# The first modulation of a two-layer decoder, computed in slabs of 256 columns

### What is the reference?

```python
c_act = jax.nn.silu(c)
ada = c_act @ w_ada[0] + b_ada[0]                 # 1024 x 6144 weights
sh1, sc1, g1, sh2, sc2, g2 = jnp.split(ada, 6, axis=-1)
h = rms_norm(x, norm_mix_gain[0]) * (1 + sc1) + sh1
proj = h @ ret_w_in                               # q, k, v, g of the retention layer
q, k = rotary(q, positions), rotary(k, positions)
```

### What was edited?

The shift and scale columns of the first modulation come in four slabs of 256 columns each (two feature tiles). For slab 0 TensorE multiplies both halves with c_act; for slabs 1 to 3 it multiplies the scale half, and VectorE sums the shift half. x is turned token tile by token tile, its root mean squares are made for two tiles at a time, and the normed x is stored in xr. The first two units run with the feature tiles in the outer loop, so that a feature tile of h is used for both units as soon as it is there; the slabs stand between the tiles. The angles of the rotary come after all eight feature tiles, and their sines after the evacuation of the first two units. What follows the first body is unchanged. The diff, cut to its core (renumbered counts and dropped names are left out):

```diff
+        ada_part = low_tiles[:, 1, HALF:S].rearrange("p (a n) -> p a n", n=2 * P)
+        slab_m, slab_s = (t[:, 0:4, :].rearrange("p (w a) (b n) -> p w (a b) n", w=2, n=2 * P) for t in (misc, stage))
+        slabs = (slab_h[:], slab_m, slab_s, slab_m)
...
-                sp.wait_ge(ada_acc_done, chunk * 8 + (k - 9))
+                if isinstance(chunk, int) and chunk == 2 and k < 2:
+                    sp.wait_ge(columns_full, 4)
+                else:
+                    sp.wait_ge(ada_acc_done, chunk * 8 + (k - 17))
...
-            sp.wait_ge(stage_dma[5], 16)
-            for n in range(2):
-                sp.dma_start(ada_first[:, 4 * n:4 * n + 4, :],
-                             in_w(w_ada[0])[:, 4 * n:4 * n + 4, 0:D]).then_inc(ada_first_loaded[n], 16)
+            def load_slab(g, w):
+                sp.dma_start(slabs[g][:, w], in_w(w_ada[0])[:, :, w * D + g * 256:w * D + g * 256 + 256])\
+                  .then_inc(slab_loaded[g % 3 + g // 3][w], 16)
+            sp.wait_ge(stage_dma[4], 16)
             sp.wait_ge(mean_ready, 1)
             load_pair(0, 0, in_pair(ret_w_in, 0), first=True)
-            for n, (k0, k1) in enumerate(ADA_PIECES):
-                sp.dma_start(ada_first[:, KT + k0:KT + k1, :],
-                             in_w(w_ada[0])[:, k0:k1, D:2 * D]).then_inc(ada_first_loaded[2 + n], 16)
-            sp.wait_ge(a_full, KT)
-            sp.wait_ge(sq_ready, 8)
+            for g in range(2):
+                load_slab(g, 0)
+                load_slab(g, 1)
+            sp.wait_ge(a_full, 4)
+            sp.wait_ge(sq_ready, 4)
+            load_slab(2, 0)
+            load_slab(2, 1)
+            sp.wait_ge(a_full, 7)
+            sp.wait_ge(sq_ready, 7)
             load_pair(1, 1, in_pair(ret_w_in, 256), first=True)
+            sp.wait_ge(columns_full, 2)
+            load_slab(3, 0)
+            load_slab(3, 1)
             def body(p, srcs, chunk, w_a, col_a):
...
                     for k in range(4 * j, 4 * j + 4):
                         ada_load(chunk, k, w_a, col_a)
-            with sp.Fori(0, 3) as i:
+            body(W_QK, [in_pair(ret_w_in, 512 + 256 * j) for j in range(2)], 2, w_ada[0], 2048)
+            with sp.Fori(1, 3) as i:
                 body(i * 2 + W_QK, [in_pair(ret_w_in, i * 512 + 512 + 256 * j) for j in range(2)],
...
+            log_and_exp()
             def x_square(t):
                 act.wait_ge(stage_dma[t], 16)
                 if t >= 2:
                     act.wait_ge(sq_ready, t - 1)
-                nc.scalar.activation(squared[:, t % 2, :], xin[t], ACT.Square, accum_out=x_sums[:, t:t + 1])\
+                nc.scalar.activation(x_dump[:, t % 2, :], xin[t], ACT.Square, accum_out=x_sums[:, t:t + 1])\
                   .then_inc(sq_ready, 1)
-            for t in range(6):
-                x_square(t)
-            for f in range(KT):
-                act.wait_ge(a_full, f + 1)
-                nc.scalar.activation(xT[:, f, :], pair[f % 2], ACT.Copy).then_inc(a_free, 1)
-            for t in (6, 7):
-                x_square(t)
+            def x_root(j):
+                cols = slice(2 * j, 2 * j + 2)
+                act.wait_ge(sq_ready, 2 * j + 2)
+                nc.scalar.activation(x_rstd[:, cols], x_sums[:, cols], ACT.Ln, scale=1.0 / D, bias=EPS)\
+                  .then_inc(var_ready, 1)
+                act.wait_ge(var_ready, j + 1)
+                nc.scalar.activation(x_rstd[:, cols], x_rstd[:, cols], ACT.Exp, scale=-0.5).then_inc(rstd_done, 1)
+            def first_h(k):
+                act.wait_ge(mod_done, k // 2 + 1)
+                if k == 0:
+                    act.wait_ge(xn_ready, 16)
+                scale, shift = mod[:, 0, k:k + 1], ada[:, ADA0 + k:ADA0 + k + 1]
+                nc.scalar.activation(h_hi[:, k, :], xr[:, k, :], ACT.Identity, scale=scale, bias=shift)\
+                  .then_inc(h_hi_done, 2)
+                nc.scalar.activation(xr[:, k, :], xr[:, k, :], ACT.Identity, scale=scale, bias=shift).then_inc(h_made, 1)
+            for j in range(4):
+                x_square(2 * j)
+                x_square(2 * j + 1)
+                x_root(j)
+                act.wait_ge(a_full, 2 * j + 2)
+                nc.scalar.activation(xT[:, :, token_tile(2 * j + 1)], turned(2 * j + 1), ACT.Copy).then_inc(a_free, 2)
+            prep(0, 0, first=True)
+            for k in range(KT):
+                first_h(k)
+            prep(1, 1)
+            evac(A_QK, 0, A_QK % 2, E_QK)
+            evac(A_QK, 1, (A_QK + 1) % 2, E_QK)
             act.wait_ge(angle_ready, 2)
             nc.scalar.activation(sinT[:], sinT[:], ACT.Sin).then_inc(c_trig_done, 1)
             nc.scalar.activation(cosT[:], cosT[:], ACT.Sin, scale=-1.0, bias=float(np.pi / 2)).then_inc(c_trig_done, 1)
-            log_and_exp()
-            prep(0, 0, first=True)
-            root(1, first_stat_ps, rstd, 1.0 / D)
-            act.wait_ge(ada_row_full, 1)
-            for hf in range(2):
-                nc.scalar.activation(ada_row[:, half(hf)], bank[4 + hf][0:1, :], ACT.Copy).then_inc(ada_row_done, 1)
-            for pos in range(8):
-                h_high(0, pos)
-            prep(1, 1)
-            for pos in range(8, 16):
-                h_high(0, pos)
-            in_trip(0, W_QK, A_QK, E_QK, 16, ACT.Copy, first=True)
+            prep(W_QK + 2, 0)
+            evac(A_QK, 2, A_QK % 2, E_QK)
+            evac(A_QK, 3, (A_QK + 1) % 2, E_QK)
...
+            def x_evac(j):
+                dve.wait_ge(a_full, 2 * j + 1)
+                nc.vector.tensor_copy(xT[:, :, token_tile(2 * j)], turned(2 * j)).then_inc(x_evacuated, 1)
+            def x_norm(j):
+                dve.wait_ge(stat_full, j + 1)
+                dve.wait_ge(x_evacuated, j + 1)
+                dve.wait_ge(a_free, 2 * j + 2)
+                cols = slice(2 * j * P, (2 * j + 2) * P)
+                scale = bank[6 + j % 2][:, 0:256]
+                TT(xr[:, :, cols], xT[:, :, cols], scale.unsqueeze(1).broadcast_to([P, KT, 256]), ALU.mult)\
+                    .then_inc(xn_ready, 4)
+            def part(g):
+                dve.wait_ge(slab_loaded[g % 3 + g // 3][0], 16 + g // 3 * 16)
+                if g > 1:
+                    dve.wait_ge(columns_full, g)
+                slab, acc = slabs[g][:, 0], ada_part[:, 0, :]
+                chain(TS(acc, slab[:, 0, :], c_act[:, 0:1], None, ALU.mult))
+                for kt in range(1, KT):
+                    ins = STT(out=acc, in0=slab[:, kt, :], scalar=c_act[:, kt:kt + 1], in1=acc, op0=ALU.mult, op1=ALU.add)
+                    if kt + 1 < KT:
+                        chain(ins)
+                ins.then_inc(part_done, 1)
+            def first_columns(g):
+                def both(t):
+                    return t[:, ADA0:ADA0 + 2 * KT].rearrange("p (w k) -> p w k", k=KT)[:, :, 2 * g:2 * g + 2]
+                dve.wait_ge(columns_full, g + 1)
+                ins = TT(both(ada), mod_ps(g)[:, 0:4].rearrange("p (w k) -> p w k", k=2), both(bias_a), ALU.add)
+                if g < 3:
+                    chain(ins)
+                else:
+                    ins.then_inc(ada_read, 2)
+                    dve.wait_ge(ada_read, 2)
+                at = ADA0 + KT + 2 * g
+                STT(out=mod[:, 0, 2 * g:2 * g + 2], in0=ada[:, at:at + 2], scalar=1.0,
+                    in1=vec[:, MIX0_G + 2 * g:MIX0_G + 2 * g + 2], op0=ALU.add, op1=ALU.mult).then_inc(mod_done, 1)
+            def first_low(k):
+                dve.wait_ge(h_hi_done, 2 * k + 2)
+                dve.wait_ge(h_made, k + 1)
+                TT(h_lo[:, k, :], xr[:, k, :], h_hi[:, k, :].bitcast(F32), ALU.subtract).then_inc(h_lo_done, 2)
+            x_evac(0)
+            x_evac(1)
+            x_norm(0)
+            x_evac(2)
+            x_norm(1)
+            x_evac(3)
+            x_norm(2)
+            x_norm(3)
+            dve.wait_ge(c_trig_done, 1)
+            first_columns(0)
+            prep(0, 0)
+            first_low(0)
+            part(1)
+            first_low(1)
+            first_columns(1)
+            for g in (2, 3):
+                part(g)
+                first_low(2 * g - 2)
+                first_low(2 * g - 1)
+                first_columns(g)
+            first_low(6)
+            first_low(7)
+            prep(W_QK + 1, 1)
...
             TS(sinT[:], angle, PI, -PI, ALU.min, ALU.max).then_inc(angle_ready, 1)
             dve.wait_ge(angle_ready, 1)
             STT(out=cosT[:], in0=sinT[:], scalar=-1.0, in1=sinT[:], op0=ALU.mult, op1=ALU.max).then_inc(angle_ready, 1)
-            dve.wait_ge(c_trig_done, 1)
-            for k in range(KT):
-                ada_tile(0, k)
-            prep(0, 0)
-            for n, (k, _) in enumerate(ADA_PIECES[ROW_PIECES:]):
-                dve.wait_ge(ada_first_loaded[2 + ROW_PIECES + n], 16)
-                raw = ada_first[:, KT + k, :]
-                if n == 0:
-                    ins = TS(ada_rest, raw, c_act[:, k:k + 1], None, ALU.mult)
-                else:
```

(199 more changed lines are left out.)

### What does the profiler show before the change?

The page is one execution under the profiler, slowest core; times in us unless marked ns, Lnnn a source line. Parts: engine busy times, 40 slices in busy tenths (PEclk is TensorE's granted clock), DMA queues, the critical chain, the costliest instruction groups (busy, mean ns, idle before and its releaser), DMA issues.

```text
span 2942.6 us, 33026 instructions
## 1 busy us (share of the span) xinstructions
PE 2886.6 (98%) x12756; PEld 2322.4 (79%) x12756; DVE 1820.0 (62%) x2252; ACT 1043.3 (35%) x1340; POOL 339.8 (12%) x486
## 2 busy tenths in 40 slices
PE   7999999999999999999999999999999999999999
PEld 5778888777777888888888787876766888888887
DVE  6666557655547877686856354245454887768673
ACT  5112133322324333333335344334244433333331
POOL 1000000100002000111111001122121200011110
PEclk8999999999999999999999999999999999999999
DMA  6557556663222444654412324455352244475441
GB/s 237 172 200 252 190 176 224 227 225 119 77 71 92 156 152 158 227 209 165 144 43 100 115 77 143 143 129 118 87 117 80 97 172 157 148 259 183 136 136 58
DMA packets 186861, 439.48 MB, mean 149 GB/s; under 512 B 12977, under 2 KB 74852, under 8 KB 186724
## 3 DMA queue, kind: packets, MB, share of 16 engines
q0 software_dynamic: 61616, 222.34, 22.8%
q1 hardware_dynamic: 125108, 215.26, 22.0%
HBM read 314.09 MB, written 123.34 MB: 149 GB/s over the span
## 4 chain that ended last, share of the span: by engine, by line
PE 91%; DVE 4%; DMA 2%; ACT 2%; issue 1%; POOL 0%; SPq 0%; DVEq 0%; ACTq 0%; POOLq 0%
PE ps L2559 7%; PE ps L2557 7%; PE ps L2558 7%; PE ps L2721 6%; PE ps L2723 6%; PE ps L2725 6%; PE ps L2853 4%; PE ps L2391 4%; PE ps L2387 4%; PE ps L2390 4%; PE ps L2483 3%; PE ps L2487 3%; PE ps L2486 3%; PE ps L2347 3%; PE ps L2353 3%; PE ps L2350 3%
## 5 line engine op out<-in xcount | busy, mean ns | idle before, releaser
L2721 PE MATMUL ps<-z_hi,w_hi 128*128 128x512 f32 x768 | 298.8, 389 | 0.0
L2723 PE MATMUL ps<-z_lo,w_hi 128*128 128x512 f32 x768 | 298.8, 389 | 0.0
L2725 PE MATMUL ps<-z_hi,w_lo 128*128 128x512 f32 x768 | 298.8, 389 | 0.0
L2557 PE MATMUL ps<-h_hi,w_hi 128*128 128x512 f32 x576 | 224.4, 390 | 0.0
L2559 PE MATMUL ps<-h_hi,w_lo 128*128 128x512 f32 x576 | 224.1, 389 | 0.0
L2558 PE MATMUL ps<-h_lo,w_hi 128*128 128x512 f32 x576 | 224.1, 389 | 0.0
L2387 PE MATMUL ps<-z_hi,w_hi 128*128 128x512 f32 x512 | 203.5, 397 | 0.0
L2391 PE MATMUL ps<-z_hi,w_lo 128*128 128x512 f32 x512 | 199.4, 390 | 0.0
L2390 PE MATMUL ps<-z_lo,w_hi 128*128 128x512 f32 x512 | 199.2, 389 | 0.0
L1516 DVE TENSOR_TENSOR w_lo<-w_raw,w_hi 128x2048 fp32r<-128x2048 f32 x52 | 118.9, 2286 | 112.2 <-ACT w_hi L992 112.2
L1794 DVE SCALAR_TENSOR_TENSOR xT<-ps,ada,xT 128x512 f32<-128x512 f32 x128 | 93.9, 748 | 147.4 <-PE ps L2391 147.4
(11 more groups left out here) (386 smaller groups left out, 6643.5 us busy)
## 6 DMA issues: line engine op xcount, KB each, us to landing
t_s<-misc POOLq DMA_DIRECT2D x28, 1792.0 KB, 6.9
misc<-t_s POOLq DMA_DIRECT2D x98, 512.0 KB, 4.1
misc<-w_ada SPq DMA_DIRECT2D x80, 512.0 KB, 4.8
w_raw<-w_mlp_in SPq DMA_DIRECT2D x32, 1024.0 KB, 5.4
w_raw<-ret_w_in SPq DMA_DIRECT2D x24, 1024.0 KB, 7.9
x_s<-xT SPq DMA_DIRECT2D x12, 1024.0 KB, 6.5
xT<-x_s SPq DMA_DIRECT2D x12, 1024.0 KB, 11.1
a_bufs<-w_mlp_out SPq DMA_DIRECT2D x12, 1024.0 KB, 22.7
```

The lines of the kernel that those rows point to most:

```text
L2557: MM(out, hi, b_hi[:, k, :], start=k == 0 and i in (0, 1, 3), stop=False, skip_group_check=True)
L2721: MM(bank[at + m], hi, ring_b(z_hi, slot)[:, cols], start=first and i not in (2, 4, 5), stop=False, skip_group_check=True)
L2723: MM(bank[at + m], hi, ring_b(z_lo, slot)[:, cols], start=False, stop=False, skip_group_check=True)
L2725: mm = MM(bank[at + m], lo, ring_b(z_hi, slot)[:, cols], start=False, stop=last, skip_group_check=True)
```

### How fast was the old version?

| What | us |
|---|---|
| median of 3 runs (lowest to highest) | 2940.03 (2937.32 to 2942.51) |
| the profiled execution, its own time | 2944.18 |
| the profiled execution, its span | 2942.6 |
| PE busy in the span | 2886.6 (98%) |
| DVE busy in the span | 1820.0 (62%) |
| ACT busy in the span | 1043.3 (35%) |

### What was predicted before the run?

VectorE's chain to the lanes of chunk 2, not TensorE, was taken as the limit: lanes 4 us later, near 120 us, plus 1.5 us for a lower clock, gave 2945.5 us, range 2937 to 2955.

### What happened to the run time?

Change in run time: +0.57%.

The changed kernel is slower: 2957.6 us, median of 4 runs (2955.84 to 2961.37), against 2940.9 us for the kernel before on the same chip (4 runs, 2937.32 to 2942.51). The ratio is 1.0057, 95% interval 1.0041 to 1.0073; the difference of the medians is 16.7 us. The profiled execution's span is 2957.1 us, against 2942.6 us.

The account below looks back on a forecast made before the run.

Parts of the forecast that it names:

- TensorE's earlier start is lost in a wait for VectorE: First two units: TensorE ends them near 74 us, 5 us gained, then waits longer for chunk 2's lanes, losing the gain.
- the angles now stand in the path: VectorE before the rotary: 8.7 us of angles now follow the last low part; rotary at T + 19, 89 us against 84.76.
- the last low part of h ends at 67 to 78 us, likeliest 70: End of the modulated norm, time T: ready after three rounds, from a first matmul near 32 us.
- the two predicted prices: Slab products on TensorE: one column takes 0.24 us by L2427 to 0.45 us by L2466.
- The three rounds: First two units: each round is 24 matmuls (5.8 us) and one scale slab of 16 products, 10 to 13 us with clock losses.
- The strongest way to the other side: TensorE at full clock, VectorE meets T at 59 us: lanes 6.8 us earlier, 2933 us; faster by over 0.2% had chance 0.13.
- The 1.5 us added for a lower clock after a longer halt: TensorE after its halt for chunk 2's lanes: 1.5 us more for a lower clock.
- The 4 us that the lanes were forecast to be late: VectorE's lanes of chunk 2: ready near 120 us, 4 us later, as the stretch from rotary to lanes' end stays 31.3 us.

### Why was the prediction right in direction and wrong in size?

The main cause of the loss: after the change VectorE finishes the lanes of modulation chunk 2 (partial sums that TensorE adds up in the second body) at 133.7 us instead of 116.05, TensorE halts 12.8 us for them instead of 3.0, and the kernel's time follows this moment. Moving it in three ways moved the kernel along. Moving only the halt, with the lanes added up behind the second body's first two units, gained nothing: 2961.09 us against 2957.6. "Low part of h" stands for h_lo, the last step of the modulated norm:

| Kernel | last low part of h ends, us | lanes of chunk 2 end, us | lanes against before, us | kernel against before, us |
|---|---|---|---|---|
| before | 76.9 | 116.05 | | |
| changed | 83.8 | 133.7 | +17.6 | +16.7 |
| changed, lane sums at the end of the units | 83.9 | 133.4 | +17.4 | +19.2 |
| changed, angles early | 83.8 | 123.5 | +7.4 | +5.2 |
| changed, an eighth of the slab products | 62.0 | 111.2 | -4.8 | -4.7 |
| changed, both | 68.9 | 108.0 | -8.1 | -9.2 |

The last column has medians, each against runs of the kernel before that were timed beside it. In the six profiled executions the time from the lanes' end to the end of the span is 2821.5 to 2826.6 us.

The 17.6 us have two main parts. The last low part of h ends 6.9 us later (83.8 against 76.9). From there to the rotary's start it takes 17.6 us instead of 7.9, since the angles and the sines now stand in between. From the rotary to the lanes' end it takes 32.3 us instead of 31.3. The sum, 6.9 + 9.7 + 1.0, is 17.6 us.

VectorE is not the only engine that is late there. TensorE reached the halt at 120.9 us instead of 113.1, so with lanes that were ready in time it would still have gone on 4.9 us later than in the kernel before (116.05 us). With the angles early the halt fell to 1.9 us and the kernel stayed 5.2 us slower. So some 11 us of the loss lie on VectorE alone; for the other 5 both engines are late.

**That TensorE's earlier start is lost in a wait for VectorE: right about the wait, wrong about what there was to lose.** The prediction said that TensorE would begin the units earlier, end the first two near 74 us instead of 79.5, and lose these 5 us in a longer halt for the lanes. TensorE began its 128 x 512 matmuls at 39.5 us instead of 53.0, but ended the first two units at 87.3 us, 7.8 us later than before. It halted 12.8 us for the lanes of chunk 2 all the same.

**That the angles now stand in the path: right.** Predicted were 18.9 us from the last low part of h to the rotary, measured 17.6. With the angles and sines alone put into VectorE's idle time ahead of the first columns, the lanes ended 10.2 us earlier and the kernel took 2947.06 us, 10.5 us less than the changed kernel.

**That the last low part of h ends at 67 to 78 us, likeliest 70: wrong, and this is the step that failed.** It ended at 83.8 us. Of the 13.8 us beyond the likeliest value, 7.5 came before the first unit: its first matmul was put near 32 us and came at 39.5. The landing of slab 0 was not the reason (put at 24 us; the first product began at 22.98). But its 32 products on TensorE took 13.8 us, or 0.43 us each, where the lower of the two predicted prices, 0.24 us, makes 7.7. Then TensorE waited another 2.7 us for a weight split of VectorE, which stood idle before and makes it only behind the first columns. At 0.24 us the products alone fill the 8 us that the prediction gave from the landing to the first matmul, so this wait had no room in it. The other 6.3 us came between the first matmul and the last low part: 44.3 us, where 38 were given (70 less 32). The three rounds, from the columns of one slab to those of the next, took 16.0 us (with the wait for the weight split in it), 13.0 and 11.2 us, where 10 to 13 each were given.

**The reason below it is the clock.** The prediction priced a slab product at 0.24 to 0.45 us and a matmul of the first units at 0.24 us, and allowed only some loss of clock beside it. TensorE's granted clock was 0.50 of full while it ran slab products alone (23 to 36.8 us), and 0.63 from 36.8 to 64 us. It had fallen to 0.50 at 22.6 us already, just before the first product, in a stretch of waits (TensorE was busy for 2.81 of the 7.00 us from 16 to 23 us), and it stayed there through 13.8 us of products. In the first two rounds the slab products took 4.4 and 4.2 us, not far from the lower price (3.8). But the granted clock, 1.00 when the products of a slab began, fell to 0.50 during them, and most of the 128 x 512 matmuls behind them came 0.43 us apart instead of 0.23. In all three rounds about 36 of the 96 matmuls of the first two units came so, which makes some 7 us (an estimate from these figures). With seven of eight products left out, the clock was 1.00 from 36.8 to 64 us, the last low part of h ended at 62.0 us and the kernel took 2937.12 us. The products thus cost twice: their own time, and the clock of the matmuls behind them. The Trainium skill, page "TensorE: Matmul & The Clock Gate", section "Part 1: The HAM clock gate", gives the array two clocks, 1.2 and 2.4 GHz, with the slower one as the default that activity lifts; the two levels agree with the 0.43 and 0.23 us here. The same section of the Trainium skill gives 426.7 ns from start to start for back-to-back matmuls of N = 512 at the lower clock, and the rows here show 0.43 us.

**The strongest way to the other side** was a full clock and the last low part at 59 us, for 2933 us. With an eighth of the products the clock was full from 36.8 us on, the last low part came at 62 us, and the kernel took 2937 us: the link from that moment to the kernel's time was sized about rightly, but in the changed kernel the condition was not met.

**The 1.5 us added for a lower clock after a longer halt** do not show in the kernel's time. The lower clock itself is there: behind the 12.8 us halt the granted clock was 0.50 for 4.9 us (133.7 to 138.6 us), behind the 3.0 us halt of the kernel before for 3.4 us. But TensorE then waited for VectorE again, 2.0 us for the lanes of chunk 3 against 3.1 us before, and the kernel lost no more than the lanes did.

The predicted change was 5.5 us, the measured one 16.7, outside the range of 2937 to 2955 us. The 4 us that the lanes were forecast to be late, plus the 13.8 us by which the last low part was mis-sized, make 17.8 us, next to the 17.6 measured. Two smaller errors, 1.3 us too much from the last low part to the rotary and 1.0 us too little from there to the lanes, almost cancel.

What stays open: how fast a version would be that multiplies the slabs whole without slowing the clock, and how much of the 14.0 us that VectorE waits for the weights of chunk 2 between the rotary and the lanes could be saved by earlier transfers. Neither was tried.

### What carries over to other kernels?

An engine that starts its main work earlier gains nothing if another engine's chain is what it meets next; follow that chain to the next wait before counting the gain, and ask which work that used to run in idle time now stands in it. Ask also when the work ends: here TensorE began 13.5 us earlier and ended the first two units 7.8 us later. Price a stream of tiny matmuls at the lower granted clock as well as at the full one, and the large matmuls behind it too. The old profile can give both prices: in the kernel before, products of this shape took 0.24 us at a clock of 1.00 and 0.45 us at 0.50.

### What had not been expected

For slab 0 TensorE was busy for 13.77 of 13.80 us with one-column products, and its clock stayed at 0.50 through all of it. Busy time in a profile is no sign of a full clock. The Trainium skill, page "Trainium Kernel Development and Optimization", section "Performance Expectations", calls matmul busy time a bad metric for the distance from the roof; it also names the weight loads' busy share as a good one, and here that was 13.68 of 13.80 us at half the clock, so the granted clock has to be read beside it.

Moving the angles into VectorE's idle time and taking seven of eight products away did not add up: alone they gained 10.5 and 20.5 us, together 25.0 us (2957.6 to 2932.65). The second takes away the idle time that the first one fills: with both, the first high part of h came 9.1 us late for TensorE.
